# A hybrid decoder layer on eight cores: bias-table load one head ahead, stores on another queue, cache gathers as four separate writes

**Profile.** How to read it: one execution, slowest core, us unless ns; L and a number is a source line. 1 busy time by engine, 2 the same in 40 slices (tenths; PEclk the granted TensorE clock), 3 DMA queues, 4 the chain that set the end, 5 groups by cost and what they waited for, 6 DMA issues and landing times.

```text
span 2078.5 us, 23644 instructions; the slowest of 8 cores (2053.7 to 2078.5 us)
## 1 busy us (share of the span) xinstructions
PE 1235.8 (59%) x8407; PEld 681.4 (33%) x8407; DVE 634.4 (31%) x972; ACT 441.1 (21%) x779; POOL 241.7 (12%) x287
## 2 busy tenths in 40 slices
PE   4336687676476574848585665769751036456454
PEld 4223332233243332424342433345330013233232
DVE  1540112301123334143333334253352402332223
ACT  1530001201131212222131312133132112111111
POOL 1421210011111111101111111011000000000010
PEclk9998888689787887979797878889885557766676
DMA  4538730059586867385664747322215454556341
GB/s 127 197 108 192 176 84 2 21 124 179 127 171 142 171 160 173 118 190 143 184 177 130 179 131 190 103 70 61 69 31 189 139 157 140 163 183 203 103 161 56
DMA packets 175198, 281.94 MB, mean 136 GB/s; under 512 B 7022, under 2 KB 160254, under 8 KB 165019
## 3 DMA queue, kind: packets, MB, share of 16 engines
q1 hardware_dynamic: 139422, 151.53, 26.5%
q0 software_dynamic: 3072, 100.47, 19.7%
q10 hardware_dynamic: 32589, 28.43, 5.1%
HBM read 258.96 MB, written 122.13 MB: 183 GB/s over the span
## 4 chain that ended last, share of the span: by engine, by line
PE 48%; DMA 25%; DVE 12%; ACT 6%; issue 6%; ACTq 2%; POOL 1%; DVEq 0%; SPq 0%; POOLq 0%
PE bank L492 28%; PE bank L1103 7%; DMA arena<-gscr 7%; DMA kvo<-arena 6%; DMA arena<-ckv 5%; ACT arena L337 4%; DMA arena<-wout 3%; DMA arena<-win 3%; PE bank L594 3%; DVE arena L339 2%; PE bank L749 2%; DVE arena L449 2%; ACTq L88 2%; DVE bank L881 2%; PE bank L868 1%
## 5 line engine op out<-in xcount | busy, mean ns | idle before, releaser
L492 PE MATMUL bank<-arena 128*128 128x512 bf16 (+2 forms) x3776 | 652.2, 326 | 26.7 <-POOL arena L409 14.7
L492 PEld LDWEIGHTS bank<-arena 128*128 128x128 bf16 x3776 | 301.9, 99 | 354.2 <-issue 63.2
L337 ACT ACTIVATE arena<-bank 128x512 f32<-128x512 f32 (+6 forms) x286 | 157.5, 571 | 606.4 <-PE bank L749 198.0
L339 DVE COPY arena<-bank 128x512 bf16<-128x512 bf16 (+4 forms) x238 | 113.6, 478 | 506.1 <-ACT arena L337 235.5
L409 POOL CAST arena<-arena 128x1024 bf16<-128x1024 f32 x120 | 128.2, 1069 | 436.8 <-PE bank L492 150.9
L1047 PE MATMUL bank<-arena 128*128 128x128 bf16 x336 | 44.7, 304 | 183.5 <-ACT arena L337 176.1
L1103 PE MATMUL bank<-arena 128*128 128x512 bf16 (+1 forms) x576 | 145.5, 420 | 1.3 <-DVE arena L1088 1.3
L920 PE MATMUL bank<-arena 128*128 128x64 bf16 (+2 forms) x456 | 73.2, 237 | 119.2 <-ACT arena L895 86.6
L881 DVE SCALAR_TENSOR_TENSOR bank<-bank,arena 128x256 f32<-128x256 f32 (+1 forms) x252 | 92.3, 367 | 157.5 <-PE bank L868 104.0
L749 PE MATMUL bank<-arena 128*128 128x512 f32 (+1 forms) x48 | 34.8, 880 | 177.5 <-DMA arena<-gscr 177.5
L1047 PEld LDWEIGHTS bank<-arena 128*128 128x128 bf16 x336 | 31.4, 134 | 195.9 <-issue 195.9
(11 more groups left out here) (119 smaller groups left out, 1049.6 us busy)
## 6 DMA issues: line engine op xcount, KB each, us to landing
kvs<-ckv POOLq DMA_DIRECT2D x60, 1536.0 KB, 13.5
arena<-win SPq DMA_DIRECT2D x120, 512.0 KB, 7.7
arena<-ckv SPq DMA_DIRECT2D x16, 1536.0 KB, 9.0
arena<-ckv SPq DMA_DIRECT2D x48, 384.0 KB, 4.3
arena<-xo SPq DMA_DIRECT2D x16, 1024.0 KB, 6.1
arena<-wout SPq DMA_DIRECT2D x32, 512.0 KB, 4.6
kvo<-arena ACTq DMA_DIRECT2D x48, 256.0 KB, 2.8
arena<-xc SPq DMA_DIRECT2D x8, 1024.0 KB, 7.4
```

The costliest lines, as they stand in the source:

```text
L337: P.op("act", lambda h: h.activation(out, in_, AF.Copy), reads=reads, writes=writes)
L339: P.op(eng, lambda h: h.tensor_copy(out, in_), reads=reads, writes=writes)
L492: P.op("pe", lambda h, k=k: h.matmul(bk(bnk)[:, 0:n], wv[:, k, :], hT[:, k, t0:t0 + n], start=(k == 0), stop=(k == 15)), reads=[rw, r_H], ...
```

**Timings so far.**

- time, median of 2 runs: 2071.18 us (2059.92 to 2082.44)
- profiled execution: 2080.08 us, span of its slowest core 2078.5 us
- spans of the eight cores: 2053.7 to 2078.5 us, mean granted clock 0.803 to 0.808
- busy share: TensorE 59%, VectorE 31%, ScalarE 21%, GpSimd 12%
- chain that ended last: TensorE 48%, DMA 25%, VectorE 12%, ScalarE 6%, issue 6%
- its DMA pieces: `gscr` 7%, `kvo` 6%, `ckv` 5%, `wout` 3%, `win` 3%

**Reference program.**

```python
def mixer_sublayer(x, conv_prefix, attend, norm_pre, w_in, ...):
    h = rms_norm(x, norm_pre)
    z = jnp.einsum('btd,de->bte', h, w_in)
    q, k, v, g_att, c_a, c_b, g_conv = jnp.split(z, SPLIT_POINTS, axis=-1)
    ...
    att = attend(q, k, v).reshape(N, T, D_ATTN)   # logits + rel_bias, three dilations merged
    ...
    mix = jnp.concatenate([att * jax.nn.silu(g_att), c * jax.nn.silu(g_conv)], axis=-1)
    y = jnp.einsum('bte,ed->btd', mix, w_out)
    new_kv = jnp.stack([k, v], axis=2)
    return x + rms_norm(y, norm_post), new_conv, new_kv
...
# prompt: new_kv_prompt = the last 2048 K/V rows; sample: the cache shifted by its four new rows
kv_s.append(jnp.concatenate([buf, kvs], axis=1)[:, kvs.shape[1]:])
```

**Patch.** The load of `Th` goes from ScalarE's queue to SyncE's and is issued for the next head, right behind the flip of this one (head 0 has its own ahead of the loop). The stores of K and V go from ScalarE's queue to SyncE's. The four-row tails of K and V for the samples share one tile `ksm2` and leave in four DMAs a head instead of eight, on SyncE. In the sample stage a cache tile that is gathered in four DMAs has four resources, one for each quarter, where it had one.

```diff
--- before.py
+++ after.py
@@ -675,7 +675,7 @@
     o_kf = wal(sa, 1040 * 4); o_vf = wal(sa, 1040 * 4)
     o_Th = wal(sa, 768 * 4)
     o_kst = [wal(sa, 4 * 128 * 4) for _ in range(2)]
-    o_ksm = wal(sa, 128 * 4)
+    o_ksm = wal(sa, 2 * 128 * 4)
     o_Pt = [wal(sa, 1024) for _ in range(3)]
     o_an = wal(sa, 4096); o_ad = wal(sa, 4096)
     qT = [A.v(o, 1040, BF16) for o in o_qT]; r_qT = [R(), R()]
@@ -688,7 +688,7 @@
     vf = A.v(o_vf, 1040); r_vf = R()
     Th = A.v(o_Th, 768).rearrange("p (a c) -> p a c", a=3); r_Th = R()
     kst = [A.v(o, 512).rearrange("p (t d) -> p t d", t=4) for o in o_kst]; r_kst = [R(), R()]
-    ksm = A.v(o_ksm, 128); r_ksm = R()
+    ksm2 = A.v(o_ksm, 256).rearrange("p (a d) -> p a d", a=2); r_ksm = R()
     Pt = [A.v(o, 512, BF16) for o in o_Pt]; r_Pt = [R(), R(), R()]
     an = A.v(o_an, 1024); r_an = R()
     ad = A.v(o_ad, 1024); r_ad = R()
@@ -742,8 +742,13 @@
                     head_w.setdefault(h2, {})[name] = load_w(winv[:, :, col:col + 128])
             return f
 
+        def st_Tload(h2):
+            def f():
+                if h2 < 12:
+                    P.dma("sync", Th, bass.AP(gs_d.tensor, h2 * 3 * 383, [[1, 128], [383, 3], [1, 256]]), reads=[r_gs], writes=[r_Th], lane="th")
+            return f
+
         def st_T():
-            P.dma("act", Th, bass.AP(gs_d.tensor, hd * 3 * 383, [[1, 128], [383, 3], [1, 256]]), reads=[r_gs], writes=[r_Th], lane="th")
             for (c0, n) in [(0, 512), (512, 256)]:
                 b_ = nextbank()
                 P.op("pe", lambda h, b_=b_, c0=c0, n=n: h.matmul(bk(b_)[:, 0:n], jf, Th.rearrange("p a c -> p (a c)")[:, c0:c0 + n],
@@ -803,15 +808,17 @@
                     P.op("pe", lambda h, tt=tt, t=t: h.transpose(bk(b_)[:, 128 * tt:128 * tt + 128], srcf[:, 128 * t:128 * t + 128], identf),
                          reads=[rsrc, r_id], writes=[r_bank[b_]])
                 copy_op("dve" if half == 0 else "act", kst[ki], bk(b_).rearrange("p (t d) -> p t d", t=4), [r_bank[b_]], [r_kst[ki]])
-                P.dma("act", kvo_v[:, 4 * half:4 * half + 4, col:col + 128], kst[ki], reads=[r_kst[ki]], lane=f"o_kv{ki}")
+                P.dma("sync", kvo_v[:, 4 * half:4 * half + 4, col:col + 128], kst[ki], reads=[r_kst[ki]], lane=f"o_kv{ki}")
                 if half == 1:
                     b2 = nextbank()
+                    kv_i = 1 if isv else 0
                     P.op("pe", lambda h: h.transpose(bk(b2)[0:16, 0:128], srcf[:, 1024:1040], identf), reads=[rsrc, r_id], writes=[r_bank[b2]])
-                    copy_op("dve", ksm[0:16, :], bk(b2)[0:16, 0:128], [r_bank[b2]], [r_ksm])
+                    copy_op("dve", ksm2[0:16, kv_i, :], bk(b2)[0:16, 0:128], [r_bank[b2]], [r_ksm])
                     if isv:
-                        P.op("pool", lambda h: h.tensor_copy(vs_new[0:16, hd, :], ksm[0:16, :]), reads=[r_ksm], writes=[r_vs])
-                    for b in range(4):
-                        P.dma("act", kvs_d[b, 2044:2048, col:col + 128], ksm[4 * b:4 * b + 4, :], reads=[r_ksm], lane=f"o_ks{b}")
+                        P.op("pool", lambda h: h.tensor_copy(vs_new[0:16, hd, :], ksm2[0:16, 1, :]), reads=[r_ksm], writes=[r_vs])
+                        for b in range(4):
+                            dst = bass.AP(kvs_d.tensor, (b * 2048 + 2044) * 3072 + 128 * hd, [[3072, 4], [1536, 2], [1, 128]])
+                            P.dma("sync", dst, ksm2[4 * b:4 * b + 4, :, :], reads=[r_ksm], lane=f"o_ks{b}")
             return f
 
         def st_vblk(g0):
@@ -829,7 +836,9 @@
         if hd == 0:
             steps.append(st_w("q", colq))
             steps.append(st_w("k", colk))
+            steps.append(st_Tload(0))
         steps.append(st_T)
+        steps.append(st_Tload(hd + 1))
         steps.append(st_w("v", colv))
         for a in [(1024, 512, 0), (1536, 512, 512), (2048, 16, 1024)]:
             steps.append(st_q(*a))
@@ -1012,7 +1021,7 @@
     o_s4 = wal(ss_, 256)
     o_jo = wal(ss_, 1024)
     gpost = A.v(o_gp, 2048); r_gp = R()
-    ck = [A.v(o, 3072) for o in o_ck]; r_ck = [R(), R()]
+    ck = [A.v(o, 3072) for o in o_ck]; r_ck = [[R() for _ in range(4)] for _ in range(2)]
     kbs = A.v(o_kb, 1536, BF16); r_kbs = R()
     vbs = [A.v(o, 1536, BF16) for o in o_vb]; r_vbs = [R(), R()]
     kts = [A.v(o, 1536, BF16).rearrange("p (h k) -> p h k", h=12) for o in o_kt]; r_kts = [R(), R()]
@@ -1024,7 +1033,7 @@
     xr = [A.v(o, 2048) for o in o_xr]; r_xr = [R(), R()]
     yo = A.v(o_yo, 2048); r_yo = R()
     s4a = A.v(o_s4, 64); r_s4 = [R() for _ in range(9)]
-    so_res = [r_gp, r_kbs, r_sps, r_rds, r_oss, r_junk_o, r_yo] + r_ck + r_vbs + r_kts + r_pts + r_xr + r_s4
+    so_res = [r_gp, r_kbs, r_sps, r_rds, r_oss, r_junk_o, r_yo] + r_ck[0] + r_ck[1] + r_vbs + r_kts + r_pts + r_xr + r_s4
     phase_fence(att_res, so_res)
     P.dma("act", gpost, npost_d.partition_broadcast(128), writes=[r_gp], lane="gp")
     P.op("dve", lambda h: h.memset(s4a, 0.0), writes=r_s4)
@@ -1035,11 +1044,11 @@
         if ct < 3:
             for jj in range(4):
                 src = bass.AP(ckv_d.tensor, (b * 2048 + 16 * 32 * ct + jj) * 3072, [[16 * 3072, 32], [1, 3072]])
-                P.dma("sync", ck[i][32 * jj:32 * jj + 32, :], src, writes=[r_ck[i]], lane=f"ck{i}_{jj}")
+                P.dma("sync", ck[i][32 * jj:32 * jj + 32, :], src, writes=[r_ck[i][jj]], lane=f"ck{i}_{jj}")
         else:
-            P.dma("sync", ck[i], ckv_d[b, 1536 + 128 * (ct - 3):1536 + 128 * (ct - 3) + 128, :], writes=[r_ck[i]], lane=f"ck{i}_0")
-        copy_op("act", kbs, ck[i][:, 0:1536], [r_ck[i]], [r_kbs])
-        copy_op("dve" if ci % 3 == 2 else "pool", vbs[i], ck[i][:, 1536:3072], [r_ck[i]], [r_vbs[i]])
+            P.dma("sync", ck[i], ckv_d[b, 1536 + 128 * (ct - 3):1536 + 128 * (ct - 3) + 128, :], writes=r_ck[i], lane=f"ck{i}_0")
+        copy_op("act", kbs, ck[i][:, 0:1536], r_ck[i], [r_kbs])
+        copy_op("dve" if ci % 3 == 2 else "pool", vbs[i], ck[i][:, 1536:3072], r_ck[i], [r_vbs[i]])
         for g4 in range(3):
             b_ = nextbank()
             for hh in range(4):
```

**Forecast.** The prediction took the kernel to be bound by TensorE through the twelve heads, with two stops a head not its own work. It summed 150 + 18 + 24 = 192 us off 2071, predicting 1882 us, range 1835 to 1950.

**Effect.** Faster: a run takes 4.8% less time than it did.

The kernel after the change takes 1977.29 us (median of 11 runs; before, measured beside it, 2080.29 us). The ratio is 0.9522 with a 95% interval of 0.9486 to 0.9558, about 99 us less. The profiled execution took 1981.01 us, its slowest core 1979.5 us.

A forecast was written before the change was run, and what follows sets the result against it.

The forecast's parts named there:

- The bias table: Twelve heads: loading Th one head ahead removes most of TensorE's 177.5 us wait for it, counted as 150 us.
- ScalarE's issues and the merged tails: Heads: ScalarE loses store issues and merged tails save four issues a head, about 1.5 us a head, 18 us.
- The gathered tiles: Sample stage opening: with a resource per quarter, two and a half tiles take 23 us instead of 47, 24 us less.
- The later gathers: Gathered cache tiles after the opening: mostly hidden behind the output tiles, so nothing was added.
- The way to end slower: Sync queue: V and gate weight loads behind stores and Th cost 339 us, less 192: 2218 us; slower given 0.02.

**Why the prediction was wrong: a wait that covered other work.**

**The main cause.** The change made the kernel 4.8% faster (ratio 0.9522; medians 2080.29 and 1977.29 us) because TensorE no longer waits for the bias table: 177.5 us in twelve waits became 5.1 us. It made it only that much faster, and not the 9% forecast, because that wait covered nearly all of 13 us of VectorE work in each head. The merge of the head before (adds, a reciprocal of 6.55 us, two multiplies) ran while TensorE stood waiting for the table; with the table there, the bias adds of the next head queue behind the merge, and TensorE stands at the product with V instead: 22.4 us before, 100.0 after. With the division of the merge (the reciprocal and one multiply) left out of the changed kernel, that wait fell to 16.4 us and the time to 1917.7 and 1924.9 us. A second part of the gain went into TensorE's own busy time, 20 to 45 us, told below.

**The bias table, forecast at 150 of 177.5 us.** This is the step that failed. That the load would be covered was right: issued a head ahead, it landed in 3.6 to 6.8 us, and only the first head waited for it. The length of a wait was taken for the time that its removal gives. With the prefetch alone put into the kernel before, the time fell by 57 us (ratio 0.9728), not 150, and the wait behind the merge came to 91.3 us there too. The chain couldn't show this: it follows the last wait only, and in the head read here the merge ended 2.4 us ahead of need. VectorE's own timeline in the same stretch showed it before anything was built: four adds, the reciprocal and two multiplies from 1007.3 to 1020.4 us, with TensorE's flip of the table beginning at 1019.4. The gaps between the merge's end and the next bias add came to 43.9 us in eleven heads, and the first head's wait fell by 8.0 us (13.1 to 5.1); an estimate from these rows is 52 us, near the 57 measured.

**There was a third layer.** With the division left out of the changed kernel, TensorE's waits for staging tiles of the K and V stores grew from 70.2 to 141.8 us (core 1); with four staging tiles as well, it waited 105.1 us for projection weights. With both of these edits in the kernel before and after, the change is worth 139 us instead of 99, less than the 192 forecast and known only loosely (129 us between the nearest two executions). So the merge is the first thing that took the gain back, the staging tiles the second, and behind both lie the weight loads.

**TensorE's busy time, which the forecast took as fixed.** In the heads of the slowest core it rose from 745.4 to 790.8 us for the same 5027 matmuls, on core 0 of the other die from 753.6 to 774.0 us. The granted clock accounts for it: summed over windows of 1 us, busy time times granted clock is 702 us before and 698 after on the slowest core, 707 and 705 on core 0, so the work stayed the same and ran slower. Two things lowered the clock. On both dies TensorE now makes two stops in a head, for the staging tile and behind the merge, where the stops for staging tile and table had followed each other almost directly, and behind each stop it goes on at 1.2 GHz. In windows with a granted clock of at most 0.55 core 0 was busy 82.9 us before and 129.1 after. One head of core 0 after the change, behind each of its two stops, and one before, behind the table's wait:

```profile
782.32:787.50 5.18, 5.07 (x12) 2.41 (x13) 4.17 (x6) 1.32 (x3) 0.28 (x1) 0.50 0.38 106
799.22:805.00 5.78, 5.78 (x17) 2.33 (x18) 0.00 (x0) 0.76 (x2) 0.00 (x0) 0.50 1.11 303
```

```profile
996.49:999.40 2.91, 2.91 (x6) 1.44 (x6) 1.46 (x2) 0.60 (x1) 0.00 (x0) 0.50 0.14 34
```

With the division left out of the changed kernel the second stop went, and TensorE's busy time in the heads fell from 776.7 to 745.2 us (core 1). The rest, some 25 us, is seen on one die only: on the die of the slowest core the clock stood at 0.81 of full in a stretch near the first heads, while the other die kept to its two levels, 2.4 and 1.2 GHz. A stretch of core 7 in the kernel after:

```profile
536.00:546.00 10.00, 10.00 (x61) 4.88 (x59) 0.86 (x2) 1.87 (x4) 2.72 (x4) 0.81 0.60 143
```

**ScalarE's issues and the merged tails, forecast at 18 us.** Not measured alone. The whole change less its other two parts, each run singly, leaves 16 us, give or take about 14 by their intervals, which neither shows the 18 nor speaks against it. The traces show where it may lie: with the stores on the sync queue, TensorE's wait for staging tiles is 65.8 us, with only the table's load moved 98.8. The Trainium skill (DMA: Bandwidth & Descriptors, section Issuing engines are not separate DMA queues) says that issuing on several engines saves only the issue time, since the transfers share the same 16 engines; the trace agrees, with a median landing of a K or V store of 2.8 us from either queue.

**The gathered tiles, forecast at 24 us.** Right in size, in part by luck. With this part alone the kernel before took 2053.64 us beside 2079.99, 26 us less (interval of the ratio 0.9827 to 0.9925), and the sample stage of the changed kernel fell from 425.8 to 404.1 us. The four quarters had waited for one another because they wrote to one resource. But the opening, where all 24 us were counted, gave 16.8 (52.3 to 35.5 us from the first load to the first output matmul): it loads three tiles, not two and a half, and a tile whose quarters travel together took 12 to 14 us, not the 9.2 of a tile loaded whole. The later gathers, put at nothing, gave the other 5.

**The way to end slower**, weight loads that stand behind stores and table in the sync queue, didn't occur: TensorE waited 0.4 us for weights in the heads. Waits for weights came up, 105.1 us, once the merge's division and the staging wait were out of the way; whether the order of the sync queue causes them or the traffic of the DMAs was not separated.

**What to carry to other kernels.**

Before a wait is counted as a gain, read what the other engines do within it, on their own timelines and not only on the chain: what they finish there for nothing will be paid for when the wait goes, and the gain is nearer to the gap to the next engine's finish (here 52 us, with 57 measured) than to the length of the wait (177.5). Work that ends one iteration, such as a merge with a slow reciprocal, blocks the first small operation of the next on an engine that runs in order; it costs nothing only while something else is later. One long stop of TensorE that is split into two shorter ones can cost clock: here 20 us and more of busy time for the same matmuls. Transfers into separate parts of one tile want separate resources, or the dependency tracker runs them one after another.

**What was not expected of the hardware.**

- A third granted clock level. On die 1 in the profiled execution after the change, a fully busy stretch of core 7 (536 to 546 us) ran at 0.81; the rows of the kernel before hold only the two levels of 2.4 and 1.2 GHz and their averages. The Trainium skill (TensorE: Matmul & The Clock Gate, Part 1, Seeing it yourself) describes a peak-current limit that takes a whole die to 13/16 of the clock, 81%. The trace agrees on the level and the whole die: in windows of 1 us with a granted clock of 0.78 to 0.84 cores 4 to 7 were busy 116 to 124 us in the heads, cores 0 to 3 at most 9. It is no mark of the changed kernel: the kernel before without the division and with four staging tiles has it on core 5 (480 to 490 us, fully busy, 0.81). How often it comes in executions without a trace isn't known.
- VectorE's multiplies grew in the merge. Mean 1225 ns each in the heads before, 1382 (L956) and 1703 (L957) after, while the reciprocal stayed at 6553. In one head after the change GpSimd casts weights at 795.98 and 797.63 us, beside the two slow multiplies (796.27 and 798.20); in one head before, its cast was over at 1010.0, during the adds and ahead of the multiplies. The Trainium skill (SBUF — State Buffer, Terms) names a port pair that VectorE and GpSimd hold by turns, each blocking the other; the slower multiplies beside casts fit, but no run here separated it. It is 7 us in all.
- Four quarter loads in flight at once each take 10 to 11 us instead of 4 to 5, yet a gathered tile is there after 12 to 14 us instead of some 18 (an estimate: four quarters one after another at 4.7 us each, the mean of ten in the kernel before).
